# Token units: the sample tile's two output halves on both column halves of TensorE

**Profile.** The page is one execution under the profiler, slowest core; times in us unless marked ns, Lnnn a source line. Parts: engine busy times, 40 slices in busy tenths (PEclk is TensorE's granted clock), DMA queues, the critical chain, the costliest instruction groups (busy, mean ns, idle before and its releaser), DMA issues.

```text
span 2313.4 us, 27873 instructions
## 1 busy us (share of the span) xinstructions
PE 2164.0 (94%) x10138; PEld 1509.3 (65%) x10138; DVE 912.3 (39%) x1686; ACT 405.3 (18%) x908; POOL 279.5 (12%) x532
## 2 busy tenths in 40 slices
PE   6999899998898889899999999999989898999998
PEld 4767647766666666676767665577656565666766
DVE  3110337675677431211111113476757763222110
ACT  2000132103331230100010002311033303201001
POOL 3440000001001420000343000000000024000000
PEclk9999899998998999999999999999999999999999
DMA  5454406827684643364544433267278756325651
GB/s 180 138 148 137 136 2 231 294 85 271 196 270 155 205 133 109 117 238 164 167 138 131 131 115 115 72 248 254 70 253 284 228 174 200 91 95 196 215 159 59
DMA packets 318450, 382.02 MB, mean 165 GB/s; under 512 B 24413, under 2 KB 301478, under 8 KB 316778
## 3 DMA queue, kind: packets, MB, share of 16 engines
q1 hardware_dynamic: 292802, 257.15, 36.0%
q0 software_dynamic: 19712, 118.79, 14.3%
q10 hardware_dynamic: 5800, 4.30, 0.6%
HBM read 374.56 MB, written 92.91 MB: 202 GB/s over the span
## 4 chain that ended last, share of the span: by engine, by line
PE 82%; DVE 8%; issue 4%; ACT 3%; DMA 2%; POOLq 1%; POOL 0%; SPq 0%; DVEq 0%; ACTq 0%
PE ps L705 55%; PE ps L756 12%; ACT scratch L1195 2%; PE ps L798 1%; PE ps L808 1%; PE ps L895 1%; DVE area L1637 1%; DVE best L1635 1%; PE ps L967 1%; PE ps L879 1%; PE ps L864 1%; DMA area<-in_cache_c_kv 1%; PE ps L768 1%; PE ps L1046 1%; PE ps L1023 1%
## 5 line engine op out<-in xcount | busy, mean ns | idle before, releaser
L705 PE MATMUL ps<-h,ring 128*128 128x320 f32 x3200 | 882.4, 438 | 14.0 <-issue 10.5
L705 PEld LDWEIGHTS ps<-h,ring 128*128 128x128 f32 x3200 | 612.5, 192 | 276.4 <-issue 27.7
L705 PE MATMUL ps<-area,ring 128*128 128x320 f32 x1280 | 346.1, 433 | 8.6 <-DVE area L1518 6.2
L756 PE MATMUL ps<-ring,h 128*128 128x256 f32 (+3 forms) x1440 | 317.8, 380 | 9.7 <-DVE h L1504 7.0
L705 PEld LDWEIGHTS ps<-area,ring 128*128 128x128 f32 x1280 | 242.7, 190 | 111.6 <-DVE area L1518 7.8
L756 PEld LDWEIGHTS ps<-ring,h 128*128 128x128 f32 (+1 forms) x1440 | 241.5, 176 | 80.5 <-issue 21.1
L1514 DVE TENSOR_TENSOR silu<-ps,rs 128x320 f32<-128x320 f32 x64 | 31.5, 492 | 453.5 <-PE ps L705 453.5
L624 POOL DMA_DIRECT2D out_s_a_kv<-in_cache_a_kv x96 | 46.6, 489 | 1262.4 <-PE ps L756 615.9
L418 POOL DMA_DIRECT2D area<-in_cache_c_idx x256 | 137.9, 539 | 223.2 <-issue 204.7
L1195 ACT ACTIVATE scratch<-ps 128x512 f32<-128x512 f32 (+4 forms) x272 | 139.9, 562 | 127.4 <-PE ps L1023 81.9
L1635 DVE MAX8 best<-area 64x8 f32<-64x2112 f32 x64 | 150.4, 2350 | 6.8 <-DVE area L1637 6.1
(11 more groups left out here) (234 smaller groups left out, 1786.9 us busy)
## 6 DMA issues: line engine op xcount, KB each, us to landing
out_s_a_kv<-in_cache_a_kv POOLq DMA_DIRECT2D x64, 1020.0 KB, 7.9
ring<-in_w_in SPq DMA_DIRECT2D x80, 512.0 KB, 4.8
area<-in_cache_a_kv SPq DMA_DIRECT2D x72, 512.0 KB, 6.5
ring<-in_ffn_wg SPq DMA_DIRECT2D x64, 512.0 KB, 4.6
ring<-in_ffn_wu SPq DMA_DIRECT2D x64, 512.0 KB, 7.5
ring<-in_ffn_wd SPq DMA_DIRECT2D x64, 512.0 KB, 5.4
ring<-in_w_gate SPq DMA_DIRECT2D x48, 512.0 KB, 6.4
area<-in_cache_c_kv POOLq DMA_DIRECT2D x176, 128.0 KB, 3.8
```

The source lines that it names most:

```text
L705: last = mm(bank(b, T), w[:, j, c0:c0 + P], rhs[:, j, :], start=(j == 0), stop=(j == k - 1))
L756: last = mm(dst, h3[:, k, t0:t0 + rows], w[:, k, :], start=(k == 0), stop=(k == KD - 1))
```

**Timings so far.**

| what | value |
|---|---|
| median time of three runs | 2316.15 us |
| profiled execution, own time | 2315.08 us |
| its span | 2313.4 us |
| mean granted TensorE clock | 0.975 |
| PE busy | 2164.0 us (94%) |
| DVE busy | 912.3 us (39%) |
| ACT busy | 405.3 us (18%) |
| share of L756 (token units) in the chain that ended last | 12% |

**Task.**

```python
def mixer_inputs(h, w_in, qna, kna, qnc, knc, pos):
    z = h @ w_in
    qa, ka, va, bu, bb, bc, qc, kc, vc, qi, ki, wi = jnp.split(z, cuts, axis=-1)
    qa = rope(rmsnorm(heads(qa, A_HEADS), qna), pos)      # 12 heads of 64
    ka = rope(rmsnorm(heads(ka, A_HEADS), kna), pos)
    va = heads(va, A_HEADS)
    qc = rope(rmsnorm(heads(qc, C_HEADS), qnc), pos)      # 8 heads
    kc = rope(rmsnorm(heads(kc, C_KV_HEADS), knc), pos)   # 2 heads
    vc = heads(vc, C_KV_HEADS)
    qi = rope(qi.reshape(bsz, t, IDX_HEADS, IDX_DIM), pos)
    ki = rope(ki[:, :, None, :], pos)[:, :, 0]
    ...
```

**Modification.** The units `qi`, `qc`, `kc`, `ka` and `qa` (11 of 15 in each layer) are in `SPLIT`. Their sample tile is projected by two matmuls of 128 output columns per step, the first half to partitions 0 to 63 and the second to partitions 64 to 127 of PSUM, in place of one of 256 columns on 64 partitions. `z`, `zt` and `y` hold the sample tile in the same layout, 128 partitions by 128 columns. So the reduction, the scaling and the sample tile's turn become narrower, two transposes of 64 rows become one of 128, the sample rows of each `ka` unit are stored by two DMAs in place of one, and the new `vc` rows lie on partitions 64 to 127.

```diff
+SPLIT = ("qi", "qc", "kc", "ka", "qa")
...
-        cP, cPT, cPT_new = scratch[:, 2048:3136], scratch[:, 3136:4160], scratch[0:64, 4160:4224]
+        cP, cPT, cPT_new = scratch[:, 2048:3136], scratch[:, 3136:4160], scratch[64:128, 4160:4224]
...
-        k_out = count("k_out", 16 * 10)
+        k_out = count("k_out", 16 * 13)
...
                     for m, (t0, rows) in enumerate(TILES):
+                        if m == 2 and kind in SPLIT:
+                            last = sample_halves(n, w)
+                            continue
...
+                def sample_halves(n, w):
+                    at = (2 * (n % 2) + 1) * 512
+                    for k in range(KD):
+                        for half in range(2):
+                            cols = w[:, k, half * P:(half + 1) * P]
+                            dst = ps[half * 64:half * 64 + 64, at:at + P]
+                            if TOKEN_UNITS[n][0] == "qc":
+                                cols = w[:, k, :].rearrange("p (g r d) -> p g r d", g=2, r=2)[:, :, half, :]
+                                dst = dst.rearrange("p (g d) -> p g d", g=2)
+                            last = mm(dst, h3[:, k, NPROMPT:T], cols, start=(k == 0), stop=(k == KD - 1))
+                    return last
...
-                    for j in range(1 if kind in ("ki", "kc") else 2):
+                    if kind in ("ki", "kc"):
                         for m, (t0, rows) in enumerate(TILES):
-                            last = tr(bank(4 + j, rows, at=t0), y3[0:rows, m, j * P:(j + 1) * P], ident[0:rows, 0:rows])
+                            last = tr(bank(4, rows, at=t0), y3[0:rows, m, 0:P], ident[0:rows, 0:rows])
+                    else:
+                        for j in range(2):
+                            for m in range(2):
+                                tr(bank(4 + j, P, at=m * P), y3[:, m, j * P:(j + 1) * P], ident)
+                        last = tr(bank(4, P, at=NPROMPT), y3[:, 2, 0:P], ident)
...
-                    rest = bank(b + 1, cols, NSAMP)
+                    split = kind in SPLIT
+                    rest = bank(b + 1, P) if split else bank(b + 1, cols, NSAMP)
...
-                    act.dma_start(out[f"s_a_kv{g}"][bass.ds(l, 1), :, A_WIN[g] - NT:, s].rearrange("o b t h d -> (o b) t (h d)"),
-                                  src[0:NSAMP, 2, c0:c0 + 256]).then_inc(sem.sem, 16)
+                    rows = out[f"s_a_kv{g}"][bass.ds(l, 1), :, A_WIN[g] - NT:, s].rearrange("o b t h d -> (o b) t (h d)")
+                    if s == 1:
+                        act.dma_start(rows, src[0:NSAMP, 2, c0:c0 + 256]).then_inc(sem.sem, 16)
+                    else:
+                        for half in range(2):
+                            act.dma_start(rows[:, :, half * P:(half + 1) * P],
+                                          src[half * 64:half * 64 + 64, 2, 0:P]).then_inc(sem.sem, 16)
...
+                        if heads == 4:
+                            step(red(stat[0], zt[:, 0:640].rearrange("p (q d) -> p q d", d=HD), AX.X, ALU.add))
...
                         for m in range(3):
-                            last = tt(z3[:, m, 0:w]..., stat[3][:, m * heads:(m + 1) * heads]..., ALU.mult)
+                            n_ = 2 if m == 2 else heads
+                            zm = z3[:, m, 0:n_ * HD].rearrange("p (q d) -> p q d", d=HD)
+                            last = tt(zm, zm, stat[3][:, m * heads:m * heads + n_]..., ALU.mult)
...
-                        rows = sum({"ki": 2, "kc": 2, "ka": 2}.get(TOKEN_UNITS[t][0], 0) for t in TURNED[:s])
+                        rows = sum({"ki": 2, "kc": 2, "ka": 3}.get(TOKEN_UNITS[t][0], 0) for t in TURNED[:s])
```

More of the change, by code:

```diff
@@ L1073, in values @@
                         pe.wait_ge(c_pT_new.sem, c_pT_new.at(l, b + 1))
-                        mm(bank(3, P, 64), cPT_new, vc3[0:64, 2, :], start=False, stop=True).then_inc(c_out.sem, 1)
+                        mm(bank(3, P, 64), cPT_new, vc3[64:128, 2, :], start=False, stop=True).then_inc(c_out.sem, 1)
                     pe.wait_ge(c_q.sem, c_q.at(l, 1))
@@ L1255, in samples @@
                     def samples(dst, f):
[L1256 to L1261, removed]
+                        return fn(dst[:, 2, 0:P] if split else dst[0:NSAMP, 2, 0:cols], rest, f)
                     both(z3, ACT.Copy)
@@ L1268, in token_unit @@
                             copy(vc3[:, 0:2, :], two[:, :, P:256])
-                            copy(vc3[0:NSAMP, 2, :], bank(b + 1, P, NSAMP, at=P))
+                            copy(vc3[64:128, 2, :], ps[64:128, (b + 1) * 512:(b + 1) * 512 + P])
                         samples(zt3, ACT.Square).then_inc(z_ready.sem, 1)
                         act.wait_ge(head_rec.sem, head_rec.at(l, NORMED.index(n) + 1))
-                        w = 6 if kind == "kc" else 12
+                        w = 6 if kind == "kc" else 10
                         fn(hs[:, 36:36 + w], hs[:, 24:24 + w], ACT.Sqrt).then_inc(head_rs.sem, 1)
@@ L1280, in token_unit @@
                         act.dma_start(out["s_c_kv"][bass.ds(l, 1), :, :, 1].rearrange("o b t g d -> (o b t) (g d)"),
-                                      vc3[0:NSAMP, 2, :]).then_inc(v_out.sem, 16)
+                                      vc3[64:128, 2, :]).then_inc(v_out.sem, 16)
                 def out_rows(g, s, src, c0, sem):
@@ L1293, in turn @@
                     act.wait_ge(y_turned.sem, y_turned.at(l, s + 1))
[L1294 to L1298, removed]
+                    if kind in ("ki", "kc"):
+                        last = copy({"ki": kiT, "kc": kcT[:, :]}[kind], bank(4, T))
+                    else:
+                        dst = {"qi": qiT, "qc": qcT3, "ka": kaT3, "qa": qaT3}[kind][:, 2 * i:2 * i + 2, :]
+                        copy(dst[:, :, 0:NPROMPT], ps[:, 4 * 512:6 * 512].rearrange("p (j c) -> p j c", j=2)[:, :, 0:NPROMPT])
+                        last = copy(dst[:, :, NPROMPT:T], bank(4, P, at=NPROMPT).rearrange("p (j t) -> p j t", j=2))
                     last.then_inc(t_ready.sem, 1)
@@ L1554, in turned_unit @@
                         k = NORMED.index(n)
-                        stat = [hs[:, 12 * j:12 * j + 3 * heads] for j in range(4)]
-                        step(red(stat[0].rearrange("p (m q) -> p m q", m=3), zt3[:, :, 0:w].rearrange("p m (q d) -> p m q d", d=HD),
-                                 AX.X, ALU.add))
+                        stat = [hs[:, 12 * j:12 * j + (10 if heads == 4 else 6)] for j in range(4)]
+                        if heads == 4:
+                            step(red(stat[0], zt[:, 0:640].rearrange("p (q d) -> p q d", d=HD), AX.X, ALU.add))
+                        else:
+                            step(red(stat[0].rearrange("p (m q) -> p m q", m=3), zt3[:, :, 0:w].rearrange("p m (q d) -> p m q d", d=HD),
+                                     AX.X, ALU.add))
                         step(ts(stat[1], stat[0], 1.0 / HD, EPS, ALU.mult, ALU.add))
@@ L1561, in turned_unit @@
                         for m in range(3):
-                            last = tt(z3[:, m, 0:w].rearrange("p (q d) -> p q d", d=HD), z3[:, m, 0:w].rearrange("p (q d) -> p q d", d=HD),
-                                      stat[3][:, m * heads:(m + 1) * heads].unsqueeze(2).to_broadcast([P, heads, HD]), ALU.mult)
+                            n_ = 2 if m == 2 else heads
+                            zm = z3[:, m, 0:n_ * HD].rearrange("p (q d) -> p q d", d=HD)
+                            last = tt(zm, zm, stat[3][:, m * heads:m * heads + n_].unsqueeze(2).to_broadcast([P, n_, HD]), ALU.mult)
                         step(last)
@@ L1918, in constants @@
     inv = (10000.0 ** (-(np.arange(half, dtype=np.float32) / half))).astype(np.float32)
-    pos = np.concatenate([np.arange(NPROMPT), PAST + np.tile(np.arange(NT), NB), np.zeros(64)]).astype(np.float32)
+    pos = np.concatenate([np.arange(NPROMPT), PAST + np.tile(np.arange(NT), 2 * NB)]).astype(np.float32)
     ang = (pos[:, None] * inv[None, :]).astype(np.float32).reshape(3, P, half).transpose(1, 0, 2)
```

**Forecast.** TensorE bounds layer one's units, with VectorE close behind; VectorE already limits layer two. Layer savings of 14.7 and 12.2 us, less 2 for stores, give about 25 us: 2291 us, 8 times in 10 between 2281 and 2303.

**Effect.** Run time went down by 1.4%.

The changed kernel takes 2284.68 us (median of four runs, 2277.25 to 2288.73) against 2315.96 us for the kernel before (four runs on the same chip): a ratio of 0.986, 95% interval 0.9838 to 0.9882, 31 us faster. On a second chip it took 2282.12 us against 2316.19 us, 0.9855 (0.9835 to 0.9876).

What follows compares the result with a forecast made beforehand.

Steps and rivals of the forecast that it cites:

- The tile's cost: Sample tile on TensorE: 32 new instructions at 61.5 ns each, about 1.97 us, so a unit saves 1.6 us.
- The index units: Index units of each layer, paced by TensorE: their projection saving reaches the end, 3.2 us a layer.
- The three last query units: Last three query units of each layer: their projection saving reaches the end, about 4.5 us.
- One less transpose a turn is small: Turn of the split units on TensorE: dropping one transpose saves little; no separate amount in the sum.
- VectorE's loop sets the pace of the six middle units: Six units between index and last query units: VectorE limits the saving to about 7 of 9.6 us (layer one), 4.5 (layer two).
- The third store of each key unit: Stores of the key units: one more store lengthens an existing wait of 4.32 us; about 2 us taken off the gain.
- Narrower reduction and scaling: VectorE's loop in layer one's middle units: narrower elementwise work gives some 0.3 us a unit.

**Why the prediction was right.**

The forecast said about 25 us faster, 2291 us, with 2281 to 2303 us as the range. The kernel takes 2284.68 us, 31 us faster. The main cause is the one it named: 128-column matmuls on the two column halves of TensorE run at the same time. With the halves run one after the other, and all else as in the change, the sample tile went from 1.90 back to 3.26 us, the token stages from 314.5 to 331.6 us (347.4 before the change) and the ratio to the kernel before from 0.986 to 0.993. The order of the two halves alone accounts for 17 of the 33 us that the token stages gave, and this order still left a piece of the overlap in place. The Trainium skill, TensorEngine Tiling (Array Packing), Key Properties, says that different tiles can load weights and multiply in parallel. The trace agrees: the starts of a pair lie about 6 ns apart, and the next pair follows about 103 ns later.

Point by point:

- *The tile's cost, 1.97 us from the pairs already in the kernel.* Right: 704 instructions took 43.3 us, 61.5 ns each, exactly the pace of the older pairs. A row for the same form elsewhere in the trace was the best price to be had.
- *The index units, 3.2 us a layer.* Too small: 4.9 and 4.5 us. *The three last query units, about 4.5 us.* Too small: the stretch from the first value unit to the convolution took 68.3 us before and 61.5 after in layer one, 68.2 and 62.3 in layer two, a saving of 6.9 and 5.9 us.
- *"One less transpose a turn is small."* This is the term that was most clearly mis-sized: the forecast put it at nothing. A turn went from 1.14 to 0.61 us, though one transpose lasts about 0.11 us at the pace of its neighbours. The old turn changed shape four times, counting the step back to the projection, and each change cost about 0.09 us on top. With the old turn and its two copies put back alone, the token stages took 7.1 us more, about 6.3 us at equal granted clock (an estimate: the stages of different kernels were granted different clocks, and the same 96 projection instructions took 21.21 us at 1.00 and 22.89 us at 0.93). The Trainium skill, TensorEngine Tiling (Array Packing), Key Properties, says that changing the tiling mode drains TensorE. The trace fits that, with 0.20 us from start to start around a 64-row transpose and 0.11 us without one, but it does not show what TensorE does in the gap.
- *VectorE's loop sets the pace of the six middle units, so a part of TensorE's saving does not reach the end.* Right, and tested: without eight rounds of top-k behind those units the two stages of twelve units fell by a further 4.3 and 5.1 us (a single run). In layer one the loop kept more than forecast: these units and the turn behind them gave 3.9 us (69.43 to 65.56), not 7. VectorE's first full reduction came 2.7 us earlier in the stage, but from there to the value units it still took 44.8 us against 46.0 before: the forecast read the loop's pace from one step of 10.69 us, and the steps were 14.5, 11.2 and 10.4 us, the first with a wait of 4.2 us for a store out of `y`; a second such wait, of 2.4 us, followed. In layer two they gave 6.8 us, not 4.5: the loop's first reduction in the chain came 4.1 us earlier in the stage, and the loop itself was 2.8 us shorter. About 1.5 of the 6.8 us are the clock's: the units ahead of the loop took 24.40 us before at a granted clock of 0.88 (21.40 us at 1.00), and the first of them 8.65 us after at 0.83 (7.17 us at 1.00).
- *The third store of each key unit costs about 2 us.* Not borne out. VectorE's waits for those stores fell from 24.7 us in four waits (the longest 12.1 us) to 14.2 us in four (5.0 us); in layer two the one in the chain fell from 3.19 to 1.93 us, and VectorE's write to `y` came 3.13 us after the first store of the unit was issued, in place of 4.52 us. The forecast's price came from a row of 4.32 us for the store of the `kc` unit, which the change leaves as one. Why the buffer comes free sooner with split stores was not tried. In layer one the wait (2.8 us before, off the chain) is new in the chain because TensorE no longer hides it.
- *Narrower reduction and scaling, 0.3 us a unit.* Right in size: the loop's shortest step went from 10.69 to 10.41 us. With the old widths put back the two stages of twelve units grew by 2.8 and 0.7 us, about 1.7 us of it at equal granted clock, and the total did not move measurably.

The misses add up to the 8 us between the forecast's 24.9 and the measured 32.9 us of the token stages: 3.0 us more in the index units, 3.8 more in the last query units, 0.8 less in the six middle units of both layers together, and the 2 us for the stores that were not paid. The two layers' middle units missed in opposite directions (3.1 us too little, 2.3 too much); that they nearly cancel is luck.

The halves run one after the other, the old turn and the old widths of VectorE's work, each alone, gave back 17.1 + 7.1 + 3.5 us, 27.7 of 32.9 us; at equal granted clock the estimate is 18.5 + 6.3 + 1.7, 26.5 of 32.1 us. The remaining 5 to 6 us were not isolated: part may be the overlap that the halves kept when run one after the other, and how the three terms act on one another was not tried.

**What to carry to other kernels.**

Where a matmul has 64 weight columns, give its output columns to both column halves and interleave the two halves step by step: the order alone decided between 1.90 and 3.26 us here. Price it from the nearest row of the same form by busy time over count, then look which engine is next in line: here VectorE's loop, with its rounds of top-k, kept some 9 us of the saving, and behind it stood the wait for the one buffer that the stores leave from. Count the changes of shape on TensorE as well as its columns; keeping five transposes in one shape was worth about half a microsecond a turn. And set the granted clock of a stage beside its time before comparing two runs: of the 3.5 us that the old widths of VectorE's work seemed to cost, about half was the clock's by estimate.

**What the runs showed of the hardware that was not expected.**

A 64-row transpose between 128-row ones is dear: it starts 0.20 us after the one ahead of it and the next instruction 0.20 us after it, against 0.11 us within one shape, although it moves half as many columns.

TensorE overlaps the halves even where the program does not interleave them: with eight steps of one half followed by eight of the other, one pair of starts at the seam lies 6 ns apart and the five after it 52 to 57 ns apart, in place of 109 ns.

The spread of the runs does not lie in the part that was changed. The token stages agree to 0.2 us between two traces of the changed kernel, while the stretch from the end of the convolution to the next projection (the prompt's attention and the sample's window attention) took 179.9 us in layer one and 173.9 in layer two of one trace, and 174.0 and 180.8 us in the other; the kernel before took 178.5 and 173.9. The granted clock goes with it: 0.93 and 0.97 in the one trace, 0.96 and 0.91 in the other, 0.94 and 0.97 before; in the first trace the same matmuls, to one record, are busy for 155.5 us in layer one and 149.3 us in layer two. The totals follow it too: the four runs of the changed kernel took 2277.25, 2280.98, 2288.39 and 2288.73 us at mean granted clocks of 0.977, 0.976, 0.972 and 0.970. Why the clock is granted differently from run to run is open; differences of totals below 7 us should be read by stage, with the clock beside them.
